# One weight ring for four stages, next stage's first blocks loaded and split ahead, and one sum for the final norm and the second mixer's norm

**Trace summary.** How to read it: one execution, slowest core, us unless ns; L and a number is a source line. 1 busy time by engine, 2 the same in 40 slices (tenths; PEclk the granted TensorE clock), 3 DMA queues, 4 the chain that set the end, 5 groups by cost and what they waited for, 6 DMA issues and landing times. The chain is left out here.

```text
span 2402.2 us, 32715 instructions
## 1 busy us (share of the span) xinstructions
PE 2322.1 (97%) x11549; PEld 1991.0 (83%) x11549; DVE 1340.6 (56%) x2423; ACT 796.4 (33%) x1216; POOL 1100.2 (46%) x728
## 2 busy tenths in 40 slices
PE   9989989999999999999999999999999989999999
PEld 7767767888888888888899999999967767888787
DVE  6576647899663222222268888888766544333322
ACT  4344522222333222222233333333332433333211
POOL 0059543455788888885058777887100300000000
PEclk8999999999999999999999999999998999999999
DMA  6223136644678777667579999999521001232232
GB/s 254 70 88 113 63 123 232 216 147 139 134 188 178 148 144 144 145 146 220 189 247 358 357 361 347 341 351 368 194 94 44 27 27 55 95 97 95 92 90 90
DMA packets 177647, 409.02 MB, mean 170 GB/s; under 512 B 55712, under 2 KB 97568, under 8 KB 170528
## 3 DMA queue, kind: packets, MB, share of 16 engines
q1 hardware_dynamic: 115296, 315.53, 39.3%
q0 software_dynamic: 61696, 84.12, 13.6%
q10 hardware_dynamic: 576, 8.39, 1.0%
HBM read 347.00 MB, written 60.95 MB: 170 GB/s over the span
## 5 line engine op out<-in xcount | busy, mean ns | idle before, releaser
L1516 DVE TENSOR_TENSOR p_lo<-p_raw,p_hi 128x1024 fp32r<-128x1024 f32 x230 | 282.4, 1228 | 492.6 <-ACT p_hi L1415 391.8
L58 PE MATMUL ps<-p_h_hi,p_hi 128*128 128x512 f32 x1152 | 454.4, 394 | 9.0 <-DMA p_big<-keys_d 6.0
L59 PE MATMUL ps<-p_h_lo,p_hi 128*128 128x512 f32 x1152 | 449.6, 390 | 0.0
L60 PE MATMUL ps<-p_h_hi,p_lo 128*128 128x512 f32 x1152 | 449.4, 390 | 0.0
L1287 POOL DMA_INDIRECT gates<-p_tok,p_g_cell x256 | 410.2, 1602 | 78.6 <-issue 78.6
L58 PE MATMUL ps<-p_w_hi,p_hi 128*128 128x384 f32 x1024 | 344.7, 337 | 7.7 <-DVE p_w_lo L1664 7.7
L60 PE MATMUL ps<-p_w_hi,p_lo 128*128 128x384 f32 x1024 | 344.2, 336 | 0.0
L59 PE MATMUL ps<-p_w_lo,p_hi 128*128 128x384 f32 x1024 | 344.0, 336 | 0.0
L1415 ACT ACTIVATE p_hi<-p_raw 128x1024 fp32r<-128x1024 f32 x144 | 152.6, 1060 | 470.9 <-PE ps L60 470.9
L58 PEld LDWEIGHTS ps<-p_h_hi,p_hi 128*128 128x128 f32 x1152 | 217.1, 188 | 54.5 <-DMA p_big<-keys_d 6.2
L60 PEld LDWEIGHTS ps<-p_h_hi,p_lo 128*128 128x128 f32 x1152 | 216.9, 188 | 45.6
(11 more groups left out here) (392 smaller groups left out, 3892.8 us busy)
## 6 DMA issues: line engine op xcount, KB each, us to landing
p_raw<-U_d SPq DMA_DIRECT2D x128, 512.0 KB, 4.1
p_raw<-V_d SPq DMA_DIRECT2D x128, 512.0 KB, 7.1
activations<-p_q SPq DMA_DIRECT2D x128, 192.0 KB
f_raw<-w_gu_d SPq DMA_DIRECT2D x44, 512.0 KB, 3.5
a_w_raw<-w_ada_d SPq DMA_DIRECT2D x32, 512.0 KB, 3.5
gates<-p_dense POOLq DMA_DIRECT2D x16, 1024.0 KB, 7.3
p_big<-activations SPq DMA_DIRECT2D x8, 1536.0 KB, 15.0
p_h_lo<-activations SPq DMA_DIRECT2D x8, 1536.0 KB, 14.5
```

What stands on the lines that cost most here:

```text
L58: pe.matmul(out, w_hi, x_hi, start=start, stop=False)
L59: pe.matmul(out, w_hi, x_lo, start=False, stop=False)
L60: return pe.matmul(out, w_lo, x_hi, start=False, stop=stop)
L1516: dve.tensor_tensor(lo[:, r % 2, :], raw[:, r, :], hi[:, r % 2, :].bitcast(F32), ALU.subtract).then_inc(lo_ready, 1)
```

**Timings so far.**

| | before |
|---|---|
| time, median of 3 runs | 2403.43 us |
| profiled execution: time / span | 2404.01 us / 2402.2 us |
| TensorE busy | 2322.1 us, 97% |
| TensorE weight load busy | 1991.0 us, 83% |
| VectorE / ScalarE / GpSimd busy | 1340.6 us (56%) / 796.4 us (33%) / 1100.2 us (46%) |
| mean granted TensorE clock | 0.979 of full speed |
| DMA moved | 409.02 MB, mean 170 GB/s |

**Task.**

```python
# first_block
x = x + g_a[:, None, :] * (mixed @ w_out[l])                  # end of stage 1
h = modulate(rmsnorm(x), sh_f, sc_f)
x = x + g_f[:, None, :] * peer(h, ...)                        # stage 2
return rmsnorm(x, final_norm)
# peer, for each token c: gates and experts of the top 16 of each of 8 heads
act = gelu(einsum('cd,chkd->chk', xb, u)); w = g * act
return einsum('chk,chkd->cd', w, expert_v[idx])
# second_block
h = rmsnorm_2(x, norm1_g[l]); proj = h @ w_in[l]              # stage 3
x = x + concatenate([a, p], axis=-1) @ w_out[l]
h = rmsnorm_2(x, norm2_g[l])
x = x + (silu(h @ w_gate[l]) * (h @ w_up[l])) @ w_down[l]     # stage 4
```

**Patch.** There is one ring of weight buffers (4 raw, 2 hi, 2 lo blocks) for all stages. While a stage ends, its queue loads the first four blocks of the next stage into the raw slots that come free, and ScalarE and VectorE split two of them between the last products and the norm; the next stage then starts with them marked as there, and with 4 `keep_awake` products in place of 12, 36 or 50. In the V tiles of stage 2 the operands change places: the weights of 128 tokens are stationary and 512 features of V stream past, into 6 banks, so that the sum lies by tokens; it is copied out and turned into xT's layout at the end (`turn_y`). The final norm and the norm of stage 3 are taken from one sum of squares: each block is squared with the scale sqrt(final_norm^2 + EPS), summed over features to one number per token, and stage 3 normalizes the unscaled xT with the gain final_norm x norm1_g_2. The final norm itself, which the residual needs, is taken later, beside the units of stage 3's attention. The norm ahead of stage 4 is summed on VectorE and finished within stage 3, as stage 1 already did, by a sum per token, a 128x4 reciprocal and root, a diagonal and one product with ones that spreads it over a bank.

```diff
...
+    def loads_ahead(self, sp, ahead):
+
+        for old in range(len(self.items) - self.R, len(self.items)):
+            self.wait_free(sp, old)
+            ahead.load(sp, old % self.R)
...
+class Ahead:
+
+    def __init__(self, nc, tag, ring, blocks):
+        self.raw, self.hi, self.lo = ring
+        self.blocks = blocks
+        self.landed = [nc.alloc_semaphore(f"{tag}_landed{e}") for e in range(4)]
+        self.hi_ready, self.lo_ready = nc.alloc_semaphore(tag + "_hi_ready"), nc.alloc_semaphore(tag + "_lo_ready")
+        self.halves = 0
+
+    def load(self, sp, e):
+        sp.dma_start(self.raw[:, e, :], self.blocks[e]).then_inc(self.landed[e], 16)
+
+    def settle(self, sp):
+        for e in range(4):
+            sp.wait_ge(self.landed[e], 16)
+
+    def split_hi(self, act, e):
+        act.wait_ge(self.landed[e], 16)
+        act.activation(self.hi[:, e, :], self.raw[:, e, :], ACT.Copy).then_inc(self.hi_ready, 1)
+
+    def split_lo(self, dve, e):
+        self.halves += 1
+        dve.wait_ge(self.hi_ready, self.halves)
+        dve.tensor_tensor(self.lo[:, e, :], self.raw[:, e, :], self.hi[:, e, :].bitcast(F32), ALU.subtract).then_inc(self.lo_ready, 1)
...
+    def sum_into(self, pe, n, ones_column):
+        pe.wait_ge(self.squared, n + 1)
+        for t in range(TT):
+            mm = pe.matmul(self.columns[:, t], self.sq[:, n % 2, t * P:t * P + P], ones_column, start=n == 0, stop=n == KD - 1)
+        mm.then_inc(self.summed if n == KD - 1 else self.added, 1)
...
+                act.wait_ge(projected, OUT + KD - 1)
+                ahead.split_hi(act, 1)
                 out_norms.square(act, KD - 1, xT[:, KD - 1, :], added, KD)
+                act.wait_ge(projected, OUT + KD)
+                ahead.split_hi(act, 0)
                 out_norms.root(act)
+                act.wait_ge(wide_step, 2)
+                act.activation(wide[:, 0:KD], wide[:, 0:KD], ACT.Sqrt)
...
+                fn, g1 = [cols[:, COLS[n]:COLS[n] + KD] for n in ("final_norm", "norm1_g_2")]
+                dve.tensor_tensor(wide[:, KD:2 * KD], fn, g1, ALU.mult)
+                dve.tensor_tensor(wide[:, 0:KD], fn, fn, ALU.mult).then_inc(wide_step, 1)
+                dve.wait_ge(wide_step, 1)
+                dve.tensor_scalar(wide[:, 0:KD], wide[:, 0:KD], EPS, None, ALU.add).then_inc(wide_step, 1)
...
+                    if m == KD - 1:
+                        ahead.split_lo(dve, 1)
...
+                ahead.split_lo(dve, 0)
                 out_norms.inverse(dve)
                 out_norms.diagonal(dve, ident[:])
...
+        ring = [ctx.enter_context(nc.sbuf_tensor("w_" + n, [P, r, SLOT], d)) for n, r, d in (("raw", 4, F32), ("hi", 2, F32R), ("lo", 2, F32R))]
+        queries, second, gated = [Ahead(nc, n, ring, [w[e] for e in range(4)])
+                                  for n, w in (("queries", w_query_d), ("second", w_in2_d), ("gated", w_gu_d))]
...
+        y_dense = even[:, 0:DT * D].rearrange("p (t d) -> p t d", t=DT)
...
+        out_norms = TokenNorm(ctx, nc, "p_out", ps[:, 2:2 + TT, 0:1], ps[:, 7, :], hot[:, 0], hot[:, 1, 0, :], EPS * EPS)
...
-                    sp.dma_start(raw[:, n, :], w_query_d[n]).then_inc(landed[n], 16)
+                    sp.sem_inc(landed[n], 16)
...
-                    for m in ORDER:
-                        if start and m == 0:
-                            pe.wait_ge(kept, BLOCKS)
-                        s = slice(m * P, m * P + P)
-                        mm = three_pass(pe, ps[:, m, 0:DTOK], hi[:, r % 2, s], lo[:, r % 2, s], w_hi[:, r % 2, :], w_lo[:, r % 2, :], start, stop)
-                    if stop:
-                        pe.wait_ge(slot_done, PICKED)
-                        for m in ORDER:
-                            pe.transpose(ps[:, m, DTOK:TOK], y_tok[:, m * P:m * P + P], ident[:]).then_inc(summed_y, 1)
-                    else:
-                        mm.then_inc(mixed, 1)
+                    for t in range(DT):
+                        for half in range(2):
+                            c, s = slice(t * P, t * P + P), slice(half * TOK, half * TOK + TOK)
+                            mm = three_pass(pe, ps[:, Y_BANK + 2 * t + half, :], w_hi[:, r % 2, c], w_lo[:, r % 2, c],
+                                            hi[:, r % 2, s], lo[:, r % 2, s], start, stop)
+                    mm.then_inc(mixed, 1)
+
+                def turn_y(c):
+
+                    if c >= 2:
+                        pe.wait_ge(fin_added, c - 1)
+                    for t in range(DT):
+                        pe.transpose(ps[:, c % 2, t * P:t * P + P], y_dense[:, t, c * P:c * P + P], ident[:])
+                    pe.transpose(ps[:, c % 2, DTOK:TOK], y_tok[:, c * P:c * P + P], ident[:]).then_inc(summed_y, 1)
 
                 pe.sem_inc(used, HOT_FREE)
-                keep_awake(pe, ps[:, 6, :], ones[:], 12)
-                pe.wait_ge(keys_in, 16)
+                keep_awake(pe, ps[:, 6, :], ones[:], 4)
                 first_pair(pe, lambda s, a, b: (hi[:, s, a:b], lo[:, s, a:b]), lo_ready, [ps[:, 0, :], ps[:, 1, :]], h_hi, h_lo,
...
+                pe.wait_ge(keys_in, 16)
...
-                out_norms.sums(pe, ones[:], 0, 0, KD)
-                keep_awake(pe, ps[:, 3, :], ones[:], 50)
+                pe.wait_ge(kept, BLOCKS)
+                pe.wait_ge(slot_done, PICKED)
+                pe.wait_ge(y_act, DT)
+                pe.wait_ge(y_dve, DT)
+                for c in range(KD):
+                    turn_y(c)
+                    if c >= 2:
+                        out_norms.sum_into(pe, c - 2, ones[:, 0:1])
+                for c in range(KD - 2, KD):
+                    out_norms.sum_into(pe, c, ones[:, 0:1])
+                keep_awake(pe, ps[:, 6, :], ones[:], 4)
+                out_norms.spread(pe, ones[:])
...
-                out_norms.squares(act, 0, [xT[:, m, :] for m in ORDER], fin_added)
-                out_norms.root(act, 0)
+                act.wait_ge(mixed, TILES - 1)
+                ahead.split_hi(act, 0)
+                act.wait_ge(mixed, TILES)
+                for t in range(DT):
+                    act.activation(y_dense[:, t, 0:TOK], ps[:, Y_BANK + 2 * t, :], ACT.Copy).then_inc(y_act, 1)
+                out_norms.load_root(act, ones)
+                for m in range(KD):
+                    out_norms.square(act, m, xT[:, m, :], fin_added, m + 1, wide[:, m:m + 1])
+                ahead.split_hi(act, 1)
+                out_norms.root(act)
...
-                for c, m in enumerate(ORDER):
-                    dve.wait_ge(summed_y, c + 1)
-                    dve.scalar_tensor_tensor(out=xT[:, m, :], in0=ps[:, m, :], scalar=modc(5, m), in1=xT[:, m, :],
+                ahead.split_lo(dve, 0)
+                dve.wait_ge(mixed, TILES)
+                for t in range(DT):
+                    dve.tensor_copy(y_dense[:, t, TOK:D], ps[:, Y_BANK + 2 * t + 1, :]).then_inc(y_dve, 1)
+                for m in range(KD):
+                    dve.wait_ge(summed_y, m + 1)
+                    dve.scalar_tensor_tensor(out=xT[:, m, :], in0=ps[:, m % 2, :], scalar=modc(5, m), in1=xT[:, m, :],
                                              op0=ALU.mult, op1=ALU.add).then_inc(fin_added, 1)
-                out_norms.inverse(dve, 0, KD, D)
-                dve.wait_ge(out_norms.rstd_ready, 1)
-                for m in range(KD):
-                    dve.scalar_tensor_tensor(out=xT[:, m, :], in0=xT[:, m, :], scalar=col("final_norm", m),
-                                             in1=out_norms.rstd[:, 0, :], op0=ALU.mult, op1=ALU.mult).then_inc(fin_done, 1)
...
+        out_norms = TokenNorm(ctx, nc, "b_out", ps[:, 7, 0:TT].rearrange("p (t o) -> p t o", o=1), ps[:, 7, :], norms.sq, norms.rstd[:, 0, :])
+        out_acc = norms.rstd[:, 1, :]
+        final = TokenNorm(ctx, nc, "b_final", ps[:, 6, 0:TT].rearrange("p (t o) -> p t o", o=1), ps[:, 6, :], rotation.x, rotation.t[:, 1, 0, :])
+        acc = rotation.t[:, 1, 1, :]
+        x_final = sem("x_final")
+        SQUARE_AT, ADD_AT, SUMS_AT, INVERSE_AT, ROOT_AT, DIAGONAL_AT, SPREAD_AT, SCALE_AT = 2, 4, 14, 15, 16, 18, 21, 23
...
-                norms.sums(pe, ones[:], 0, 0, KD)
-                keep_awake(pe, ps[:, 6, :], ones[:], 36)
-                pe.wait_ge(loaded, 16 * NLOADS)
+                keep_awake(pe, ps[:, 6, :], ones[:], 4)
...
+                def final_rows(i):
+                    if i == SUMS_AT:
+                        final.sums(pe, acc[:], ones[:, 0:1])
+                    if i == SPREAD_AT:
+                        final.spread(pe, ones[:])
+
+                attention.pe(pe, final_rows)
...
-                    if m:
-                        out_norms.sum_one(pe, ones[:], m - 1, KD)
-                out_norms.sum_one(pe, ones[:], KD - 1, KD)
+                out_norms.sums(pe, out_acc, ones[:, 0:1])
+                out_norms.spread(pe, ones[:])
...
-                norms.squares(act, 0, [xT[:, k, :] for k in range(KD)])
-                stream.split_hi(act, 0)
```

(125 more changed lines are left out.)

68 lines of the change are left out of this document (36 added, 32 removed).

**After the run.** Run time went down by 1.3%.

| | before | after |
|---|---|---|
| time, median | 2403.03 us (4 runs, 2397.07 to 2405.02) | 2370.49 us (4 runs, 2368.74 to 2381.26) |
| ratio, with 95% interval | | 0.9872 [0.9841, 0.9903] |
| profiled execution, span | 2402.2 us | 2367.3 us |

The account below looks back on a forecast made before the run. The prediction took TensorE to bound nearly every stage, its real work stopping where stages meet. Its terms, -20 -5 -5 -8 -5 +6 +5 = -32 us, gave 2371 us, range 2353 to 2388.

Parts of the forecast that it names:

- The end of stage 2: Last V product of stage 2 to stage 3's first scaled block: 36 us become 16, turned blocks about 0.85 us each, saving 20.
- The clock: First blocks of the stages: fewer idle products may leave the granted clock low, costing 5 us.
- The meetings of stages 1 and 2 and of 3 and 4: Stages 1 and 2: 8 us saved by absent loads and splits; stages 3 and 4: 12.4 us become about 7.5, saving 5.
- The sums that left TensorE: Between the last dense blocks: summing products, 1.02 us for a pair of records, go from TensorE, saving about 5 us.
- The V tiles: Stage 2: 24 products of 384 become 18 of 512; 11 us over 128 tiles, counted as only 5, DMA 94% busy.
- The final norm beside attention: Stage 3's attention: eight squares, sums and products more, plus a row sum and a spread, may cost 6 us.
- The strongest way to end slower: Three stage starts at clock near 0.7, attention losing 15 us, meetings giving half: about 2428 us; chance of slower 0.03.

**Why the prediction was right, and where its sum was wrong.**

The forecast was 2371 us and the time 2370.49 us; the sign and the size were right, but the parts were not: one forecast was 11 us too good and another 15 us too bad, and they largely cancelled. That the time came out within 1 us is luck.

**Main cause: the work that was moved ahead of the stages' meetings.** With the loads and splits ahead taken out and the rest of the change kept, the kernel took 2404.5 us, as long as the kernel before (ratio 1.000 [0.9978, 1.0022]). By the traces 20.2 us of that are direct: at each of three meetings the stage waits for a load of 512 KB blocks to land and for two splits, 6.5 to 7.0 us. Another 11.8 us are lost in stage 3 up to attention, most of them to the granted clock: with the work ahead out, the V projection ran at 0.50 of full clock, 20.9 us instead of 11. With ten idle products in the wait ahead of that projection the same kernel took 2394.2 us (ratio to the kernel before 0.9950 [0.9932, 0.9968]), so the two prices are separate and both real: 19 us by the ratios, 24 by the medians, are then left between it and the changed kernel, the price of the loads and splits. What the other parts gave without the work ahead (5.3 us where the sums left TensorE, 2.9 us in the V tiles, 2.6 us at the first two meetings) was spent again by the traces: 2.9 us in attention, 2.8 at the meeting of stages 3 and 4, 2.5 in stage 4 and 2.0 in the first part of stage 3. The last two go with a low clock over the first products of those stages, which start after 4 idle products where the kernel before had 36 and 50; with the work ahead in place neither stretch is longer than before (78.4 and 375.1 us).

**The end of stage 2, forecast at 20 us saved, measured at 9.** This was the step that failed most. From the last V product to stage 3's first scaled block I had counted 16 us; it took 27.2. I had priced a turned block at about 0.85 us, near the 0.75 us that VectorE and ScalarE each work on one. The block's pace was set by TensorE: four turns and eight records of a sum over features, in one queue, 2.45 us a block. The sum over features, products with one moving column, got no price of its own on TensorE; on the timeline it costs 0.21 us for each of 8 records a block at the lower clock, 13.7 us over eight blocks. The Trainium skill, page TensorE: Matmul & The Clock Gate, Part 3, "The mechanism", says that matmuls start and end strictly in program order; the trace agrees: a block's turns start only as the sum of an earlier block runs out (from 1747.38 to 1749.09 us as its end is modelled, next turn at 1748.94). The clock was 0.50 over that stretch (1741 to 1768 us). With the wait ahead of the turns filled by idle products, the first blocks came every 1.28 us at full clock and the way took 23.0 us, though the clock fell later all the same. By the two paces I estimate that the low clock is about 8.7 us of the 11 us of error and the queue the rest. The turned blocks themselves come from the swap in the V tiles: with its operands put back alone, the stretch from stage 2 to stage 3 took 21.6 us instead of 29.2, and the kernel 2375.6 us (ratio 0.9898 [0.9848, 0.9949]), so the swap as a whole gained nothing that the runs can show.

**The clock, forecast as a loss of 5 us, gave about 10.** I expected fewer idle products to leave the clock low at the start of stages. Stage 4 did not get slower (376.8 to 375.1 us), nor did the queries and U tiles (840.3, 840.4). What moved was a fall that the kernel before had in the middle of stage 3: its V projection ran 21 us at a clock of 0.50, the changed one 11 us at 1.00. That this is the clock alone is shown by the kernel before with ten idle products in the wait ahead of it: the projection took 11 us at 1.00, and the first part of stage 3 78.0 us up to attention instead of 88.2; the kernel took 2396.7 us against 2404.5 (ratio 0.9978 [0.9956, 0.9999]). The trace of the kernel before had shown it, with a granted clock of 0.73 over 1815 to 1835 us and 0.68 over 1835 to 1855 us; the forecast made no use of it.

**The meetings of stages 1 and 2 and of 3 and 4**, forecast at 8 and 5 us, measured 7.3 and 3.7: right in mechanism, a little large. Ahead of stage 4 the way took 9.3 us where 7.5 were forecast; the product that spreads the norm was 2.07 us of it.

**The sums that left TensorE**, forecast at 5 us, measured 5.1 (59.4 to 54.3 us over the turns and the last dense blocks).

**The V tiles**, forecast at 5 us, measured 2.9 in the two profiled executions and about 4.2 over seven traces of both layouts. The reason given, that the DMA engines bound the stretch, was not tested; it agrees with the rows, since both layouts take 4.14 to 4.17 us a tile where DMA is 94 to 95% busy at about 350 GB/s, though 6 fewer products a tile are issued.

**The final norm beside attention**, forecast at +6 us, measured +2.9 (66.3 to 69.2 us over the scores). VectorE was busy 11.55 of 20 us there, so it had room.

The strongest way to end slower that I gave, three stage starts at a low clock and attention short of VectorE, did not come: over the first 40 us of stages 2, 3 and 4 the changed kernel's granted clock is 0.91, 0.99 and 0.94, against 0.92, 1.00 and 0.91 before.

What stays open: the V projection of stage 3 is preceded by the same wait, 2.95 and 2.96 us, in both kernels, and its clock falls in the one and not in the other. Filling the wait keeps it up in both kernels where that was tried, but why the unfilled wait is harmless after the change was not settled. One trace of a kernel shows one execution: the fall is in both traces in which stages load and split for themselves and the wait is not filled, and in none of the three with the work ahead. Whether it comes in every execution of the first and in none of the second is not shown, so the 10 us that this fall is worth are less firmly the work of the change than the 20 us at the meetings.

**What to carry to other kernels.**

Where stages with buffers of their own meet, the first loads and splits of the next stage are worth their full length, here 6.5 to 7 us at each meeting, and one shared ring of buffers makes room for them. A tail that is priced by the engines with the arithmetic must be priced again on TensorE's queue: every small product between two hand-overs stands in line, at the clock which that stretch really gets. Read the granted clock by windows of a few us before calling a stretch bound: ten idle products in one 3 us wait were worth 5 to 10 us of 2400.

**What the hardware showed that I had not expected.**

A stretch can stay at the lower clock while the profile counts TensorE fully busy: 21.00 us of 21.00 at 0.50 in the V projection of the kernel before, and 5.00 of 5.00 at 0.50 in the turning of the changed one. The Trainium skill, page TensorE: Matmul & The Clock Gate, Part 1, "What's actually happening", says that "the default state is throttled, and activity releases the throttle"; these traces agree in that the clock fell behind short waits (0.60 us of work in 3.5, 2.60 in 5), but the 21 us at 0.50 show that time which the records call busy need not release it. The same 96 products of 128 columns took 11 us at 1.00 in the changed kernel, so they did not lower a full clock either.

Executions of one kernel differ by up to 0.8% here: the kernel before took 2392 to 2412 us in 19 runs, with mean granted clocks of 0.984 and 0.985 in the two shortest and 0.974 to 0.978 in the three longest. A fall such as that in stage 3 is worth 10 us, and it does not always come in the same places: in stage 1, which does the same products in both, the 128-column products of the V projection have a median of 274 ns in the trace of the kernel before and of 415 ns in that of the one after.
